# Prompt attention on row halves of the array, with masks as products and the two heads of a wide branch scored in turn

**Profiler page.** The page is one execution under the profiler, slowest core; times in us unless marked ns, Lnnn a source line. Parts: engine busy times, 40 slices in busy tenths (PEclk is TensorE's granted clock), DMA queues, the critical chain, the costliest instruction groups (busy, mean ns, idle before and its releaser), DMA issues. The chain is left out here.

```text
span 2726.9 us, 45105 instructions
## 1 busy us (share of the span) xinstructions
PE 2444.5 (90%) x17738; PEld 2046.3 (75%) x17738; DVE 1149.8 (42%) x2109; ACT 782.7 (29%) x1499; POOL 173.8 (6%) x249
## 2 busy tenths in 40 slices
PE   4994876999967779999969999897999998999998
PEld 2552666999954457777747888643999998999998
DVE  1552872555534556766723121022222122555554
ACT  1121142444423334444412011011211112444442
POOL 0000231111012100000000000010000000000000
PEclk9997986999869979988989999999999998999999
DMA  5005301333144520000011111221211112112122
GB/s 197 20 0 157 62 3 66 125 126 142 56 168 183 205 76 1 1 1 0 0 49 36 47 27 43 77 77 58 72 39 46 46 40 87 47 39 73 46 72 73
DMA packets 133719, 183.11 MB, mean 67 GB/s; under 512 B 21952, under 2 KB 111744, under 8 KB 125088
## 3 DMA queue, kind: packets, MB, share of 16 engines
q1 hardware_dynamic: 114624, 91.09, 11.7%
q0 software_dynamic: 13664, 85.46, 8.2%
q10 hardware_dynamic: 5312, 4.96, 0.5%
HBM read 162.46 MB, written 23.16 MB: 68 GB/s over the span
## 5 line engine op out<-in xcount | busy, mean ns | idle before, releaser
L2872 DVE TENSOR_TENSOR f_a_lo<-aT,f_a_hi 128x1088 fp32r<-128x1088 f32 x128 | 164.3, 1290 | 122.7 <-ACT f_a_hi L2834 121.7
L1288 PE MATMUL c_h_ps<-c_xT_hi,c_w_hi 64*128 64x256 f32 (+1 forms) x1152 | 201.2, 314 | 0.9 <-ACT c_xb L1415 0.6
L2811 PE MATMUL f_ps<-f_a_hi,f_w_hi 128*128 128x384 f32 (+1 forms) x768 | 173.9, 335 | 18.1 <-DVE f_a_lo L2872 10.9
L1288 PE MATMUL c_h_ps<-c_xT_lo,c_w_hi 64*128 64x256 f32 (+1 forms) x1152 | 189.6, 294 | 0.0
L1288 PE MATMUL c_h_ps<-c_xT_hi,c_w_lo 64*128 64x256 f32 (+1 forms) x1152 | 189.4, 293 | 0.0
L2834 ACT ACTIVATE f_a_hi<-aT 128x1088 fp32r<-128x1088 f32 x128 | 141.2, 1109 | 144.3 <-PE f_ps L2811 144.3
L2658 PE MATMUL e_ps<-e_h_hi,e_w_hi 128*128 128x384 f32 (+1 forms) x768 | 170.2, 329 | 11.5 <-DVE e_h_lo L2705 11.5
L2811 PE MATMUL f_ps<-f_a_lo,f_w_hi 128*128 128x384 f32 (+1 forms) x768 | 172.1, 332 | 0.0
L2811 PE MATMUL f_ps<-f_a_hi,f_w_lo 128*128 128x384 f32 (+1 forms) x768 | 171.7, 332 | 0.0
L2658 PE MATMUL e_ps<-e_h_lo,e_w_hi 128*128 128x384 f32 (+1 forms) x768 | 169.7, 329 | 0.0
L2658 PE MATMUL e_ps<-e_h_hi,e_w_lo 128*128 128x384 f32 (+1 forms) x768 | 169.7, 329 | 0.0
(11 more groups left out here) (449 smaller groups left out, 4725.9 us busy)
## 6 DMA issues: line engine op xcount, KB each, us to landing
aT<-in_w_ffn SPq DMA_DIRECT2D x32, 512.0 KB, 4.1
f_w<-in_w_ffn SPq DMA_DIRECT2D x32, 512.0 KB, 3.4
m_w_g<-in_w_in SPq DMA_DIRECT2D x16, 512.0 KB, 5.1
w_qkv<-in_w_in SPq DMA_DIRECT2D x8, 652.0 KB, 18.9
scratch_x<-o_x POOLq DMA_DIRECT2D x9, 512.0 KB, 4.8
hT<-scratch_x POOLq DMA_DIRECT2D x4, 1152.0 KB, 7.2
scratch_hT_kept<-hT SPq DMA_DIRECT2D x1, 4352.0 KB, 19.0
hT<-scratch_hT_kept SPq DMA_DIRECT2D x1, 4352.0 KB, 13.9
```

The lines of the kernel that those rows point to most:

```text
L1288: ins = pe.matmul(h_ps[:, h, 0:n], w1_parts[wp][rows, v, 2 * c + l + CS * half, :], xT[c % RING][xp][rows, l * n + half:l * n + half + n], ...
L2811: ins = pe.matmul(ps[f][:, b, 0:cols], w[m % 2][wp][:, k, f * P:(f + 1) * P], a[n % AB][ap][:, at:at + cols], start=(n == 0 and e == 0), s ...
L2872: dve.tensor_tensor(a_lo[n % AB][:], aT[:, KC * c + k, :], a_hi[n % AB][:].bitcast(F32), ALU.subtract).then_inc(a_split, 1)
```

**Old kernel.**

| | before |
|---|---|
| median of 3 runs | 2719.43 us (2711.71 to 2727.99) |
| the profiled execution's own time | 2728.51 us |
| its span in the profile | 2726.9 us |
| PE busy in the span | 2444.5 us (90%) |
| PEld busy | 2046.3 us (75%) |
| DVE busy | 1149.8 us (42%) |
| ACT busy | 782.7 us (29%) |
| first and last score product of the prompt's attention | 989.0 and 1368.2 us |

**Computes.**

```python
def _masked_softmax(s, mask):
    s = jnp.where(mask, s.astype(jnp.float32), NEG_INF)
    m = jnp.max(s, axis=-1, keepdims=True)
    p = jnp.where(mask, jnp.exp(s - m), 0.0)
    return p / jnp.maximum(jnp.sum(p, axis=-1, keepdims=True), 1e-30)
...
    s = jnp.einsum('bthgd,bnhd->bthgn', qg, kc) * SCALE        # compressed: 63 keys, block end <= position
...
    mask = (rel >= 0) & (rel < WINDOW) & (kpos[:, None, :] >= 0)   # window
...
    g = jax.nn.sigmoid(g_nsa.reshape(B, T, NSA_HEADS, 3))
    o = g[..., 0:1] * o_cmp + g[..., 1:2] * o_slc + g[..., 2:3] * o_win
```

**Modification.** The queries are used as they lie, 64 rows for each head, so a score product has 64 rows, and the two heads of a unit pair lie on the two row halves. In branches of up to four key tiles the two heads' products alternate; in wider ones head 0 is finished before head 1 starts. The masks are added as products of an identity with a mask, in fp32r, 64 rows at a time. Transposes are cut into two of 64 rows, each with a bank of its own; the value products into two of 64 columns. The loop over head pairs is unrolled, and a pair's output is transposed in the midst of the next pair. The score banks are four, the probability buffers six.

```diff
+            if len(tiles) > 4:
+                at.append((0, 2))
+                wanted = [((2 * v + g,), (2 * g, 2 * g + 1)) for g in range(NKV)]
+                slot = 0
+            else:
+                at.append((2 * slot, 2 * slot + 1))
+                wanted = [((2 * v, 2 * v + 1), at[-1])]
+                slot = 1 - slot
...
-                    q = qz[g][:, i * P:(i + 1) * P]
-                            ins = pe.matmul(s[:, at:at + w], q, qkT[:, NG + br - 1, k0 + at:k0 + at + w],
-                                            start=True, stop=True)
+                queries = [qkT[half(g), j, i * P:(i + 1) * P] for g in range(NKV)]
...
+                edges = {n - P: P, **({0: 2 * P} if br == WIND and i >= WT else {})}
+                at = 0
+                while at < n:
+                    w = P if at in edges else min(512 - at % 512, n - P - at)
+                    last = []
+                    for u in units:
+                        last.append(pe.matmul(scores_of(u)[:, at:at + w], queries[u % 2],
+                                              qkT[half(u % 2), NG + br - 1, k0 + at:k0 + at + w], start=True, stop=at not in edges))
+                    if at in edges:
+                        col = edges[at]
+                        for k in range(2):
+                            last = [pe.matmul(scores_of(u)[:, at:at + P], masks[half(u % 2), k, 0:P], masks[half(u % 2), k, col:col + P],
+                                              start=False, stop=(k == 1)) for u in units]
...
-                            for m in range(4 * k, min(4 * k + 4, len(tiles))):
-                                ins = pe.transpose(pt_ps[n % 2][:, m % 4, :], prob[u % AHEAD][:, m * P:(m + 1) * P], ident[:])
+                if u:
+                    for k in range(2):
+                        pe.wait_ge(pt_set[k], u)
+                for m in range(len(tiles)):
+                    for k in range(2):
+                        ins = pe.transpose(pt_ps[k][0:n, m, :], prob[u % PROBS][half(k), m * P:m * P + n], ident[half(k), half(k)])
...
-                            ins = pe.matmul(o_ps[:, g, br, :], pT[u % 2][:, m, :], v_nat[:, t, br, cols],
-                                            start=(m == 0), stop=(m == len(tiles) - 1))
+                    for k in range(2):
+                        ins = pe.matmul(o_ps[i % 2][half(k), g, br, :], pT[u % 2][0:n, m, half(k)], v,
+                                        start=(m == 0), stop=(m == len(tiles) - 1))
...
-                    if br == CMP:
-                        link(dve.tensor_tensor(s[:, 0:n], s[:, 0:n], cmp_mask[:, i, :], ALU.add))
-                    else:
-                        link.put(dve.tensor_tensor(s[:, n - P:n], s[:, n - P:n], causal[:], ALU.add))
-                        if br == WIND and i >= WT:
-                            link.put(dve.tensor_tensor(s[:, 0:P], s[:, 0:P], behind_win[:], ALU.add))
...
-            head_pairs(pe, step)
+            for u in range(U):
+                transpose(u)
+                for units, free in starts[u + 1]:
+                    score(units, free)
+                if u:
+                    values(u - 1)
+                if finishes(u):
+                    features(turn(u) - 1, u)
```

More of the change, by code:

```diff
@@ L2034, in prompt_units @@
 def prompt_units():
[L2037 to L2064, removed]
+    pairs = [(j, i, br, [0] if br == CMP else list(range(0 if br == SLC else max(0, i - WT), i + 1)))
+             for j in range(NG) for i in range(TT) for br in (CMP, SLC, WIND)]
@@ new lines, in prompt_units @@
+    slot, last, at, jobs = 0, [None] * 4, [], []
+    for v, (_, _, _, tiles) in enumerate(pairs):
+        if len(tiles) > 4:
[6 more added lines that the diff above has]
+            slot = 1 - slot
+        for units, banks in wanted:
+            jobs.append((units, max((last[k] for k in banks if last[k] is not None), default=None)))
+            for k in banks:
+                last[k] = units[-1]
@@ L2065, in score_plan, with prompt_starts @@
+    return pairs, at, jobs
+def prompt_starts(jobs, n_units, ahead):
+    starts, v = [[] for _ in range(n_units + 1)], 0
+    for u in range(-1, n_units):
+        while v < len(jobs) and jobs[v][0][-1] <= u + ahead and (jobs[v][1] is None or jobs[v][1] <= u):
+            starts[u + 1].append(jobs[v])
             v += 1
-        assert v == len(units) or v > step + 1
-    return at, before, starts
+        assert v == len(jobs) or jobs[v][0][0] > u + 1
+    return starts
 def phase_prompt(nc, d, r):
@@ L2073, in phase_prompt @@
     assert SEQ // 64 <= TOPK
[L2074 to L2077, removed]
+    pairs, s_at, jobs = prompt_units()
+    U, UT, PROBS = 2 * len(pairs), 6, 6
+    starts = prompt_starts(jobs, U, 4)
     with ExitStack() as ctx:
-        sb = lambda name, shape: ctx.enter_context(nc.sbuf_tensor("pr_" + name, shape, F32))
+        sb = lambda name, shape, dt=F32: ctx.enter_context(nc.sbuf_tensor("pr_" + name, shape, dt))
@@ L2082, in phase_prompt @@
         ident, qkT, v_nat, gates, kc_p, vc_p, oT, oTs = (r[n] for n in ("ident", "qkT", "v_nat", "gates", "kc_p", "vc_p", "oT", "oTs"))
-        causal = sb("causal", [P, P])
-        behind_win = sb("behind_win", [P, P])
-        cmp_mask = sb("cmp_mask", [P, TT, NC_P])
+        masks_f = sb("masks_f", [P, 2, 3 * P + TT * DH])
+        masks = sb("masks", [P, 2, 3 * P + TT * DH], F32R)
         any_cmp = sb("any_cmp", [P, 1])
-        qz = [sb(f"qz{g}", [P, SEQ]) for g in range(NKV)]
-        prob = [sb(f"prob{k}", [P, SEQ]) for k in range(AHEAD)]
+        prob = [sb(f"prob{k}", [P, SEQ]) for k in range(PROBS)]
         pT = [sb(f"pT{k}", [P, TT, P]) for k in range(2)]
-        o_j = sb("o_j", [P, TT, P])
+        o_j = [sb(f"o_j{k}", [P, TT, P]) for k in range(2)]
         nmax = sb("nmax", [P, U])
@@ L2094, in phase_prompt @@
         parts = sb("parts", [P, NKV, 3, DH])
[L2095 to L2100, removed]
+        s_ps = pb("s", [P, 4 * 512])
+        pt_ps = [pb(f"pt{k}", [P, TT, DH]) for k in range(2)]
+        o_ps = [pb(f"o{k}", [P, NKV, 3, DH]) for k in range(2)]
@@ L2101, in phase_prompt @@
+        h_ld, m_ld, masks_set, s_done, max_set, exp_done, pt_done = (
+            sem(n) for n in ("h_ld", "m_ld", "masks_set", "s_done", "max_set", "exp_done", "pt_done"))
         pt_set = [sem("pt_set0"), sem("pt_set1")]
-        pv_done, o_taken, oj_set, oT_done, oT_set, ch_v, oTs_set = (sem(n) for n in ("pv_done", "o_taken", "oj_set", "oT_done", "oT_set", "ch_v", "oTs_set"))
+        pv_done, o_taken, oj_set, oT_done, ch_v, oTs_set = (sem(n) for n in ("pv_done", "o_taken", "oj_set", "oT_done", "ch_v", "oTs_set"))
@@ L2103, in phase_prompt, with unit @@
+        oT_set = [sem("oT_set0"), sem("oT_set1")]
         block = ctx.enter_context(nc.Block())
[L2104 to L2111, removed]
+        half = lambda k: slice(k * DH, (k + 1) * DH)
+        def unit(u):
+            return pairs[u // 2] + (u % 2,)
@@ L2113, in _, with scores_of @@
+        def scores_of(u):
+            _, _, br, tiles, g = unit(u)
+            at = 512 * s_at[u // 2][g]
+            return s_ps[:, at:at + (NC_P if br == CMP else len(tiles) * P)]
+        keys_in = lambda br: NC_P if br == CMP else P
+        turn = lambda u: u // (U // NG)
+        finishes = lambda u: u % (U // NG) == 4 and turn(u) > 0
         @block.sync
         def _(sp):
-            for dst, name in ((causal, "causal"), (behind_win, "behind_win"), (any_cmp, "any_cmp")):
-                sp.dma_start(dst[:], d[name]).then_inc(m_ld, 16)
@@ L2117, in _ @@
-            sp.dma_start(cmp_mask[:], d["cmp_mask"]).then_inc(m_ld, 16)
+            sp.dma_start(masks_f[:], d["prompt_masks"]).then_inc(m_ld, 16)
+            sp.dma_start(any_cmp[:], d["any_cmp"]).then_inc(m_ld, 16)
+            sp.wait_ge(m_ld, 32)
             sp.dma_start(r["hT"][:, :, 0:TOK], d["hT_kept"]).then_inc(h_ld, 16)
@@ L2126, in _ @@
             pool.wait_ge(oTs_set, 1)
[L2127 to L2137, removed]
@@ new lines, in score @@
+            def score(units, free):
+                j, i, br, tiles = pairs[units[0] // 2]
+                if free is not None:
+                    pe.wait_ge(exp_done, free + 1)
+                queries = [qkT[half(g), j, i * P:(i + 1) * P] for g in range(NKV)]
+                if br == CMP:
+                    at = 3 * P + i * DH
+                    for k in range(2):
+                        for u in units:
+                            g = u % 2
+                            s = s_ps[:, 512 * s_at[u // 2][g]:512 * s_at[u // 2][g] + DH]
+                            pe.matmul(s, masks[half(g), k, 0:P], masks[half(g), k, at:at + DH], start=(k == 0), stop=False)
+                    for u in units:
+                        pe.matmul(scores_of(u), queries[u % 2], kc_p[half(u % 2), :], start=False, stop=True).then_inc(s_done, 1)
+                    return
+                n, k0 = len(tiles) * P, tiles[0] * P
```

(209 more changed lines are left out.)

45 lines of the change are left out of this document (removed).

**Forecast.** TensorE was taken to set the pace between 988 and 1382 us. Its net saving of 64 us, less 14 given back for waits, left 50: 2719 - 50 = 2669 us, range 2635 to 2710.

**After the run.** Change in run time: +3.3%.

| | before | after |
|---|---|---|
| median | 2720.87 us (4 runs) | 2815.22 us (2797.82 to 2829.94, 4 runs) |
| ratio to before | | 1.0328, 95% interval 1.0291 to 1.0365 |
| the profiled execution's span | 2726.9 us | 2809.5 us |
| PE busy in the span | 2444.5 us | 2484.4 us |
| DVE busy, ACT busy | 1149.8, 782.7 us | 1106.4, 793.1 us |

The account below looks back on a forecast made before the run.

Parts of the forecast that it names:

- 64 us less tensor work: TensorE, attention stage: 44 (value products) + 27 (transposes) + 18 (narrow scores) - 25 (masks and pieces) = 64 us saved.
- 14 us given back for waits: Attention stage: transposes waiting for both copies of the unit before, wide scores waiting for banks, reduce the gain by 14 us.
- Value products, a pair of halves at 0.08 us: Attention stage: 1,184 passes at 0.117 us become pairs of column halves at 0.08 us, saving 44 us.
- Transposes, 0.07 us a pair: Attention stage: 592 transposes at 0.116 us become pairs on row halves at 0.07 us, saving 27 us.
- Scores of narrow branches side by side, 18 us saved: 160 tiles in branches of at most four: both heads side by side save half of 40 us, less 2 for short pieces.
- Masks and pieces add 25 us: Attention stage: masks as tensor products cost 19 us, cutting wide scores into pieces 6 us.
- The 368 wide tiles gain nothing, since head follows head on one row half: Scores of wide branches: 368 of 528 tiles, no saving counted from half-row products.
- The rival named: Transpose handshake exposes 0.4 us in each of 192 units: 77 us back, about 2732 us; slower by over 0.5%: chance 0.08.

**Why the prediction was wrong.**

The forecast was 2669 us, from 64 us less tensor work and 14 us given back for waits; measured were 2815 us. The main cause is the TensorE clock: in wide branches (five key tiles or more), score and mask products that use one row half of the array, one head after the other, made the chip grant 1.2 instead of 2.4 GHz for much of the time (0.69 on the mean of the attention stage instead of 0.90). With only those products put on all 128 rows, columns unchanged, the kernel took 2751 us instead of 2815, so this is 64 of the 89 us lost. The reverse shows it too: the kernel before, with nothing changed but its score products reading 64 rows instead of 128 half of which are zeros, took 3043 us, 12% more, at a clock of 0.52 in the stage. It does not happen each time: with a third bank for the transposes and the half-row products kept, the same instructions for query tiles 4 to 7 took 78.5 us at 0.63 in one head pair and 54.3 us at 0.99 in the next.

Step by step:

- **Value products, a pair of halves at 0.08 us.** Right, even cautious: 0.066 us at 2.4 GHz. The Trainium skill, "TensorE: Matmul & The Clock Gate", section "Part 3: Packing small matmuls", says that products on different tiles of the array run concurrently. The trace agrees: 0.066 us for two, against 0.117 for one whole product before.
- **Transposes, 0.07 us a pair.** 0.078 at 2.4 GHz; close.
- **Scores of narrow branches side by side, 18 us saved.** The saving is there. With the score and mask products of query tiles 0 to 3 on 128 rows instead, busy time times granted clock of these tiles went from 36.57 x 0.63 = 23 to 45.47 x 0.72 = 33 us in a head pair, and the kernel from 2737 to 2797 us; that counts the masks and the compressed branch too.
- **Masks and pieces add 25 us.** With the mask products left out the kernel took 2726 us against 2751 with them, both with wide products on 128 rows: 25 us. That measures the masks alone, for which 19 were given.
- **Net 64 us less tensor work.** Busy time weighted with the stage's mean clock, which is rough, fell from 377.58 x 0.90 = 340 to 416.95 x 0.69 = 288 us, 52 us less. As a sum of work at 2.4 GHz it was about right; it was no sum of time.
- **The step that failed: "The 368 wide tiles gain nothing, since head follows head on one row half".** This took a half-row product to cost exactly what the full one cost. In columns it does; but every price in the sum was read at 2.4 GHz and taken off a time that holds a clock of 0.90, as if that clock would stay, and it fell to 0.69. At 1.2 GHz a pair of value products takes 0.115 us, so the gain from halves is gone. TensorE has some 50 us less work in the stage and is yet busy 39 us longer: the lower clock costs some 90 us (an estimate from these two figures). The Trainium skill, on the same page, section "Part 1: The HAM clock gate", says that the clock follows how busy the engine has been recently. Here being busy was not enough: with score products on 64 rows TensorE was busy for 60.00 of 60 us and still had 0.50, and the same products on 128 rows, half of them multiplying zeros, had 0.90 over the stage. The measurement decides.
- **The second miss: 14 us given back for waits.** Too little. TensorE's idle time in the stage went from 19 to 63 us, and nearly all of what was added lies in query tiles 0 to 3, where it went from 0.25 to 11 us in a head pair. A third bank for the transposes, so that they need not wait for VectorE's last copy, brought the kernel with full rows from 2751 to 2737 us; the 33.6 us of waits for that copy went, and 25 us of waits for exponentials appeared in their place. The rival named, that this handshake exposes 0.4 us in each unit and ends at 2732 us, had the direction, by a cause that accounts for about 18 us.
- **What the sum did not see: query tiles 0 to 3 get slower.** These, the narrow branches, took 36 us in a head pair before and 48 after, 45 us more over four pairs. With the wide products on 128 rows they are still 42 us longer than before, which eats the 20 us that query tiles 4 to 7 gain. It is not more work: busy time times clock there fell from 35.55 x 0.80 = 28 to 36.74 x 0.61 = 22 us. It is 11 us of idle time and a clock of 0.61 instead of 0.80. Putting the narrow products on 128 rows made the kernel slower (2737 to 2797 us), and releasing their scores head by head took 16 us off that, with 2.1 us of idle time left; without mask products the stretch took 43 us. None restores 36 us. Why the clock of this stretch is lower than before in every variant is open: no run put the transposes or the value products back whole.

**What to carry to other kernels.**

Half-row products are worth their place where two run side by side on the two halves; one after the other they save no column and can cost the clock of all that runs around them, so pad with zeros to 128 rows (2751 us here), or alternate the halves (2786), against 2815 in turn. Price a change of TensorE's work twice, at the clock that the profile shows and at the lower one, and ask which of the new instructions leave half of the array still. When tensor work is cut, the time of the chain through maximum, exponential and copy between two products becomes the price of a unit; look at short units first.

**What the runs showed of the hardware.**

- 1.2 GHz under full load: score products on 64 of 128 rows, TensorE busy for 681 of 700 us, granted clock 0.52; the same program with 128 rows had 0.90.
- Rows of zeros held the clock up: with queries padded with zeros, query tiles 4 to 7 of a head pair ran at 1.00 and took 56.4 us; with 64 rows they took 71.6 us at 0.71 and, in another head pair of the same run, 61.4 us at 0.86. With a third transpose bank and 64 rows the same instructions took 78.5 us at 0.63 and 54.3 us at 0.99. Identical work within one execution thus differs by 10 to 24 us through the clock alone.
- Two value products on the two column halves take 0.066 us together, one on the whole array 0.117 us, both at 2.4 GHz.
